# FFN weights loaded as rows of 16 KB, two chunks to a transfer, in a decoder layer on eight cores

## The diff under test

The DRAM layout of both FFN weights pairs two chunks in a row of 16 KB (the rows lie 17 KB apart). Up to group 2 of gate and up, and down to group 1, each half of a row is still a transfer of its own into one slot. From group 3 on one transfer of 2 MB loads a pair into two adjacent slots; SyncE waits until both are free, and TensorE waits for both halves on one semaphore. The last pair is loaded in three parts: a chunk and two halves of a chunk. The slots keep their places in SBUF, but those above the first 12 now have one name, "high".

```diff
-PITCH = 2304
+PITCH = CHUNK + 256
+PAIR_PITCH = 2 * CHUNK + 256
+PAIRED = 3
@@
+    def use_pairs(kind, numbers, start, each):
+        for m, n in enumerate(numbers):
+            plan.append((kind, n))
+            due[kind, n] = start + 2 * each * (m + 1)
@@
-        use("gu", range(8 * i, 8 * i + 8), FFN_START + 16 + 35 * (i - 1), 2.9)
-        use("down", range(4 * i - 4, 4 * i), FFN_START + 39 + 35 * (i - 1), 2.9)
-    use("down", range(4 * GROUPS - 4, 4 * GROUPS), FFN_START + 16 + 35 * (GROUPS - 1), 2.9)
+        gu_start, down_start = FFN_START + 16 + 35 * (i - 1), FFN_START + 39 + 35 * (i - 1)
+        if i < PAIRED:
+            use("gu", range(8 * i, 8 * i + 8), gu_start, 2.9)
+            use("down", range(4 * i - 4, 4 * i), down_start, 2.9)
+        else:
+            use_pairs("gu_pair", range(4 * i, 4 * i + 4), gu_start, 2.9)
+            use_pairs("down_pair", range(2 * i - 2, 2 * i), down_start, 2.9)
+    use_pairs("down_pair", range(2 * GROUPS - 2, 2 * GROUPS), FFN_START + 16 + 35 * (GROUPS - 1), 2.9)
@@
-        ring = sb("ring", [P, RING, CHUNK])
+        ring = sb("ring", [P, RING - 1, CHUNK])
+        with ExitStack() as above:
+            high = sb("high", [P, 12, CHUNK], stack=above)
+        sb("thirteenth", [P, CHUNK])
@@
+            if kind in halves_of:
+                each = halves_of[kind]
+                s = 2 * min(range(BRIEF // 2), key=lambda pair: max(free_at[2 * pair:2 * pair + 2]))
+                uses[s] += 1
+                place[key] = (s, s, 16 * uses[s])
+                place[each, 2 * n], place[each, 2 * n + 1] = place[key], (s + 1, s, 16 * uses[s])
+                if (each, 2 * n + 1) == ("down", LAST):
+                    uses[s + 1] += 1
+                    place[each, LAST] = (s + 1, s + 1, 16 * uses[s + 1])
+                waits = {}
+                for half in range(2):
+                    free, count = freed[holder[s + half]]
+                    waits[free.name] = max(waits.get(free.name, (0, None)), (count, free), key=lambda w: w[0])
+                    freed[each, 2 * n + half] = (chunk_used, used + half + 1)
+                    holder[s + half] = (each, 2 * n + half)
+                    free_at[s + half] = due[key] - 2.9 * (1 - half)
+                before[key] = [(free, count) for count, free in waits.values()]
+                used += 2
+                continue
@@
+                if kind in halves_of:
+                    src = source[kind][n]
+                    if place[halves_of[kind], 2 * n + 1][1] == s:
+                        home, at = (ring, s) if s < RING - 1 else (high, s - RING + 1)
+                        sp.dma_start(home[:, at:at + 2, :].rearrange("p a n -> p (a n)"), src[:, 0:2 * CHUNK])\
+                            .then_inc(loaded[s], 16)
+                    else:
+
+                        sp.dma_start(slots[s], src[:, 0:CHUNK]).then_inc(loaded[s], 16)
+                        half = CHUNK // 2
+                        sp.dma_start(slots[s + 1][:, 0:half], src[:, CHUNK:CHUNK + half]).then_inc(last_half, 16)
+                        sp.dma_start(slots[s + 1][:, half:], src[:, CHUNK + half:2 * CHUNK])\
+                            .then_inc(loaded[s + 1], 16)
+                    continue
+                if kind in ("gu", "down"):
+                    at = n % 2 * CHUNK
+                    src = source[kind + "_pair"][n // 2][:, at:at + CHUNK]
+                else:
+                    src = source[kind][n][:, 0:CHUNK]
@@
+    def pairs(t):
+
+        t = t.reshape(-1, 2, P, CHUNK).swapaxes(1, 2).reshape(-1, P, 2 * CHUNK)
+        return np.pad(t, ((0, 0), (0, 0), (0, PAIR_PITCH - 2 * CHUNK)))
```

More of the change, by code:

```diff
@@ L54, in decoder_layer @@
     T16 = OWN // TB
-    GROUPS = w_in_ffn.shape[0] // 8
+    GROUPS = w_in_ffn.shape[0] // 4
     HALF_W = HEADS * P
@@ L110, in decoder_layer @@
     for i in range(1, GROUPS):
-        use("gu", range(8 * i, 8 * i + 8), FFN_START + 16 + 35 * (i - 1), 2.9)
-        use("down", range(4 * i - 4, 4 * i), FFN_START + 39 + 35 * (i - 1), 2.9)
-    use("down", range(4 * GROUPS - 4, 4 * GROUPS), FFN_START + 16 + 35 * (GROUPS - 1), 2.9)
+        gu_start, down_start = FFN_START + 16 + 35 * (i - 1), FFN_START + 39 + 35 * (i - 1)
[6 more added lines that the diff above has]
+    use_pairs("down_pair", range(2 * GROUPS - 2, 2 * GROUPS), FFN_START + 16 + 35 * (GROUPS - 1), 2.9)
+    halves_of = {"gu_pair": "gu", "down_pair": "down"}
     source = {"wx": w_x, "xT": xT, "q": w_q, "k": w_k, "g": w_g, "xn": x_rows, "v": w_v, "out": w_out, "gates": gate_w,
-              "gu": w_in_ffn, "down": w_down}
+              "gu_pair": w_in_ffn, "down_pair": w_down}
     ctx = ExitStack()
@@ L316, in decoder_layer @@
         pool_steps = sem("pool_steps")
-        slots = [ring[:, n, :] for n in range(RING)] + [late[:, n, :] for n in range(8)]
-        slots += [wide[:, n, :, :].rearrange("p h n -> p (h n)") for n in range(2)]
-        slots.append(weights_slot[:, :])
+        slots = [ring[:, n, :] for n in range(RING - 1)] + [high[:, n, :] for n in range(12)]
         slots.append(brief_slot[:, :])
@@ L340, in decoder_layer @@
         out_8_used = by_use.index(("out", 9)) + 1
+        LAST = 4 * GROUPS - 1
         for key in plan:
             kind, n = key
+            if kind in halves_of:
[17 more added lines that the diff above has]
+                continue
             if kind in ("wx", "xT", "xn", "k", "gates"):
@@ L351, in decoder_layer @@
             uses[s] += 1
-            place[key] = (s, 16 * uses[s])
-            before[key] = freed[holder[s]] if s in holder else first_free.get(s)
+            place[key] = (s, s, 16 * uses[s])
+            before[key] = [freed[holder[s]]] if s in holder else [first_free[s]] if s in first_free else []
             holder[s] = key
@@ L363, in await_chunk @@
         def await_chunk(engine, *key):
-            s, count = place[key]
-            engine.wait_ge(loaded[s], count)
+            _, told, count = place[key]
+            engine.wait_ge(loaded[told], count)
         def until_used(engine, *key):
@@ L395, in _ @@
             for key in plan:
-                if before[key] is not None:
-                    sp.wait_ge(*before[key])
-                src = source[key[0]][key[1]][:, 0:CHUNK]
+                for free, count in before[key]:
+                    sp.wait_ge(free, count)
+                kind, n = key
                 s = place[key][0]
+                if kind in halves_of:
[16 more added lines that the diff above has]
+                    src = source[kind][n][:, 0:CHUNK]
                 if key == ("wx", 0):
@@ L411, in _ @@
                     continue
[L412 to L418, removed]
+                sp.dma_start(slots[s], src).then_inc(loaded[s], 16)
                 if key == RESID_AFTER:
@@ L1488 @@
              "w_g", "w_v", "w_out_rows", "w_in_ffn", "w_down"]
-    pieces = ("gate_w", "w_x", "w_q", "w_k", "w_g", "w_v", "w_out_rows", "w_in_ffn", "w_down", "xT", "x_rows")
-    shared = {k: chunks(v) if k in pieces else np.ascontiguousarray(v) for k, v in shared.items()}
+    pieces = ("gate_w", "w_x", "w_q", "w_k", "w_g", "w_v", "w_out_rows", "xT", "x_rows")
+    shared = {k: chunks(v) if k in pieces else pairs(v) if k in ("w_in_ffn", "w_down") else np.ascontiguousarray(v)
+              for k, v in shared.items()}
     maps = []
```

## The computation

```python
def reference(x, ...):                    # x: (1, 512, 2048) float32, D_FF = 5632
    hn = rmsnorm(x, pre_mix_norm)
    m = hybrid_mixer(hn, w_in, ...)       # 8 attention heads and 8 RG-LRU blocks
    x = x + rmsnorm(m, post_mix_norm)
    hn = rmsnorm(x, pre_ffn_norm)
    f = (jax.nn.silu(hn @ w_gate) * (hn @ w_up)) @ w_down
    return x + rmsnorm(f, post_ffn_norm)
```

## Where the time went without the edit

| | |
|---|---|
| time, median of 3 runs | 651.7 us (650.92 to 652.08) |
| profiled execution | 650.84 us, span 649.1 us |
| spans of the 8 cores | 647.1 to 649.1 us |
| TensorE matmul busy | 538.1 us, 83% |
| VectorE, ScalarE busy | 170.8 us, 169.0 us, 26% each |
| DMA, mean over the span | 321 GB/s, 208.12 MB in 29725 packets |

### Profiler output for the unedited kernel

How to read it: one execution, slowest core, us unless ns; L and a number is a source line. 1 busy time by engine, 2 the same in 40 slices (tenths; PEclk the granted TensorE clock), 3 DMA queues, 4 the chain that set the end, 5 groups by cost and what they waited for, 6 DMA issues and landing times.

```text
span 649.1 us, 6315 instructions; the slowest of 8 cores (647.1 to 649.1 us)
## 1 busy us (share of the span) xinstructions
PE 538.1 (83%) x2660; PEld 266.0 (41%) x2660; DVE 170.8 (26%) x289; ACT 169.0 (26%) x248; POOL 2.6 (0%) x13
## 2 busy tenths in 40 slices
PE   4899999999999999999999986666657665666665
PEld 3777666545786688633333321211112111111111
DVE  3797688533534722013100000000000000000001
ACT  3772988545526633302000000000000000000001
POOL 1000000000000000000000000000000000000000
PEclk9999999999999999999999999999999999999999
DMA  8999986789999999999999999999999999999994
GB/s 247 338 343 335 345 273 194 206 280 297 338 338 345 325 338 332 327 341 340 338 336 343 334 341 338 340 340 339 338 342 339 339 336 345 340 339 341 335 344 155
DMA packets 29725, 208.12 MB, mean 321 GB/s; under 512 B 3696, under 2 KB 3712, under 8 KB 4864
## 3 DMA queue, kind: packets, MB, share of 16 engines
q1 hardware_dynamic: 29264, 207.65, 95.5%
q10 hardware_dynamic: 432, 0.06, 0.1%
HBM read 207.17 MB, written 0.52 MB: 320 GB/s over the span
## 4 chain that ended last, share of the span: by engine, by line
PE 48%; DMA 45%; ACT 3%; DVE 2%; SPq 0%; issue 0%; DVEq 0%; ACTq 0%
DMA late<-w_in_ffn 22%; DMA ring<-w_in_ffn 15%; PE z_ps L707 8%; DMA ring<-w_down 5%; PE bank L602 5%; PE bank L498 4%; PE z_ps L436 4%; PE z_ps L438 4%; PE z_ps L437 4%; PE bank L436 3%; PE bank L438 3%; DMA ring<-xT 3%; PE bank L591 3%; PE bank L437 3%; PE bank L485 2%; PE bank L522 1%
## 5 line engine op out<-in xcount | busy, mean ns | idle before, releaser
L707 PE MATMUL z_ps<-ring,own 128*64 128x512 f32 x352 | 82.9, 600 | 28.9 <-DMA ring<-w_in_ffn 28.9
L707 PE MATMUL z_ps<-late,own 128*64 128x512 f32 x256 | 60.8, 601 | 19.9 <-DMA late<-w_in_ffn 19.9
L602 PE MATMUL bank<-ring,h_sb 128*64 128x512 f32 x216 | 51.4, 601 | 22.7 <-DMA ring<-w_down 22.7
L707 PEld LDWEIGHTS z_ps<-ring,own 128*64 128x64 f32 x352 | 22.9, 136 | 83.3 <-DMA ring<-w_in_ffn 43.4
L436 PE MATMUL z_ps<-act,wx_hi 128*128 128x512 f32 x96 | 40.4, 420 | 10.3 <-DVE act L1059 8.3
L1027 ACT ACTIVATE silu_sb<-z_ps 128x256 f32<-128x256 f32 x6 | 2.3, 384 | 172.5 <-PE z_ps L505 172.5
L1027 ACT ACTIVATE silu_sb<-bank 128x256 f32<-128x256 f32 x5 | 1.9, 384 | 153.1 <-PE bank L505 153.1
L707 PEld LDWEIGHTS z_ps<-late,own 128*64 128x64 f32 x256 | 16.7, 136 | 59.2 <-issue 31.1
L602 PEld LDWEIGHTS bank<-ring,h_sb 128*64 128x64 f32 x216 | 14.1, 136 | 59.4 <-DMA ring<-w_down 31.9
L437 PE MATMUL z_ps<-act,wx_hi 128*128 128x512 f32 x96 | 38.4, 400 | 0.0
L438 PE MATMUL z_ps<-act,wx_lo 128*128 128x512 f32 x96 | 38.2, 398 | 0.0
(11 more groups left out here) (231 smaller groups left out, 756.9 us busy)
## 6 DMA issues: line engine op xcount, KB each, us to landing
ring<-w_in_ffn SPq DMA_DIRECT2D x45, 1024.0 KB, 32.8
late<-w_in_ffn SPq DMA_DIRECT2D x32, 1024.0 KB, 32.5
ring<-w_down SPq DMA_DIRECT2D x27, 1024.0 KB, 33.5
ring<-w_out_rows SPq DMA_DIRECT2D x13, 1024.0 KB, 10.7
late<-w_down SPq DMA_DIRECT2D x11, 1024.0 KB, 33.4
ring<-w_q SPq DMA_DIRECT2D x8, 1024.0 KB, 27.9
ring<-w_g SPq DMA_DIRECT2D x8, 1024.0 KB, 16.0
ring<-w_k SPq DMA_DIRECT2D x8, 1024.0 KB, 9.1
```

Of the source, the lines that this page charges most:

```text
L602: mm = pe.matmul(banks[c // 2][hp * OWN:(hp + 1) * OWN, :], lhs, chunk(kind, n)[:, c * NC:(c + 1) * NC], start=first, stop=last)
L707: mm = pe.matmul(ps[hp * OWN:(hp + 1) * OWN, :], lhs[:, kt, :], chunk("gu", 8 * i + n)[:, at:at + NC], start=first and kt == 0, stop=last ...
```

## Timing with the edit

The edit hardly moved the run time (+0.47%).

The kernel after takes 655.2 us, the kernel before 652.1 us (medians of 6 runs each on one chip): ratio 1.0047, 95% interval 1.0035 to 1.0060, so it is slower by 3.1 us. One of the six runs of the kernel after fell into a slower state (696.6 us) and is left out of the ratio. Against the forecast of 650.7 us, with a range of 643.5 to 655, it lies just above the range and on the other side.

A forecast was written before the change was run, and what follows sets the result against it. The prediction took loading to bound the kernel from about 360 us on. It summed 651.7 - 1.2 (longer reads) + 0.4 (end) = 650.9 us, and stated 650.7 us, range 643.5 to 655.

The forecast's parts named there:

- the delay of an issue by one or two slots: Paired loads: needing two free slots delays issue 3 to 6 us, hidden because loads land 33 us after issue, eleven chunks.
- Loading bounds the kernel from about 360 us on: From about 360 us: sixteen DMA engines always busy at 339 to 341 GB/s; two chunks' 3.88 us TensorE work hides under 6.18.
- TensorE waits for nearly every chunk: From about 360 us: a 1 MB chunk takes 1.94 us on TensorE but 3.09 us to load.
- Longer reads give 0.4%, 1.2 us: FFN weight loading: half as many reads, each twice as long, give a small gain of 0.4%, -1.2 us.
- At the end 0.4 us: Kernel end: a pair landing at once makes TensorE up to 0.8 us late, of which 0.4 is counted.
- a rate higher by 2%: Load stage: if 8 KB reads have own cost, it loses 6.1 us, kernel 645.6; faster by over 0.2%: chance 0.40.
- The way to slower: Paired loads: sixteen engines further apart, slowest holds up each pair and the end; 3 us, 654.7 us; slower: chance 0.25.

## Looking back

### Why the prediction was wrong

The main cause of the 3.1 us is a hole in the loading at 320 to 350 us, on the cores where TensorE was granted 0.81 of its clock there. The step of the prediction that failed is the one that took the delay of an issue by one or two slots as hidden. At the switch from single to paired loads SyncE has to wait until two adjacent slots are both free, and since their holders had been placed one by one, the first pair waits for five more used chunks. On core 0 nothing was issued for 13.4 us, while all that was queued landed within 12 to 13 us; the rate fell from 341 to 279 and 272 GB/s. The four cores with this hole came to the last down chunks of group 9, the group before the last, at 631.3 us on average, the four without it at 628.4: 2.9 us, of which at most 0.5 is the low clock itself (629.7 against 629.1 us in the kernel before, which has no hole at either clock). The cores with the hole spanned 3.6 us more than before on average, the others 1.0.

Experiments on other chips bear this out. Where every core had a clock of 1.00 at 290 to 350 us, the same kernel had no hole and took 0.9996 (0.9978 to 1.0013) of the time before. With single loads, a full clock and only the issue of 24 loads made later by five used chunks, as for the pairs, there was no hole either, and the ratio was 0.9990; made later by ten, the hole was there, and it was 1.0024 (1.0013 to 1.0035). With paired loads and TensorE slowed by added work at a clock of 1.00, all eight cores had the hole, down to 123 GB/s, and cores 4 to 7 spanned 8.0 us more than in the kernel before. That taking the hole away gives the 3.1 us back, with 0.81 at 290 to 350 us, was not shown: no experiment met that state.

The rest, about 1 us of the span, is what the longer end takes beyond what the longer reads win. So the hole is the larger part, and not all of it; the split is worked out from one trace of each kernel.

Point by point:

- Loading bounds the kernel from about 360 us on and TensorE's work on a chunk is hidden: right for the time, as core 0 stayed at 339 to 344 GB/s from 360 us on. That TensorE waits for nearly every chunk from then on was read from core 5, one of the two with a clock of 1.00. On the other six cores of the kernel before it was busy without a pause until about 440 us, as here on core 0 (window, busy times, granted clock, DMA share, GB/s):

```profile
400.00:440.00 40.00, 40.00 (x160) 12.78 (x158) 2.35 (x4) 1.26 (x3) 0.00 (x0) 0.83 0.99 339
```

- A load lands 33 us after its issue, so that a delay of 3 to 6 us stays hidden: this is the step that failed. 33 us is the median of the loads at 300 to 650 us, most of which are issued when TensorE waits for loads and the queue is full. The first pair is issued at about 318 to 330 us, when TensorE is behind and most slots hold chunks that are loaded and not yet used. There the loads landed 11 to 14 us after their issue at a clock of 0.81 and 18 to 21 us at 1.00. The delay was not one or two chunks but five. Two numbers taken from the wrong stage and from a steady plan made a hidden delay out of an open one.
- Longer reads give 0.4%, 1.2 us: about right in size. The cores without a dip had the start of the last down chunks of group 9 1.1 us sooner than before (628.4 against 629.5), and on the chip without dips the kernel after had it 1.3 us sooner than single loads at the late issue times (628.3 against 629.6). On a third chip, with pairs in groups 4 to 8 only and no hole, the cores spanned 1.7 and 1.3 us less than before (the two dies, each known to about 1 us). That it is the length of the rows and not the smaller number of transfers is not shown. Of the Trainium skill, "DMA: Bandwidth & Descriptors", section "Measured (HBM→SBUF, 128 partitions, SWDGE, issued from GpSimd)", says that with both cores of an HBM domain streaming each gets about half of the domain's bandwidth, some 358 GB/s. The traces lie 4 to 6% under that figure: 338 to 344 GB/s on core 0 from 360 us on, with rows of 8 KB as of 16 KB.
- At the end 0.4 us, since TensorE gets two chunks at once: right in sign, too small. The sum reckoned with 1.94 us for a chunk at full clock. Two chunks took 4.43 or 5.61 us on core 0, at granted clocks of 0.76 to 0.81, and 3.65 at full clock. The last stage, from the start of those down chunks to the last matmul, grew from 12.7 us to 14.6 on the cores without a hole. On another chip it took 13.9 us with pairs to the end and 12.7 with single loads from group 9 on. The forecast had no term for the clock. With single loads, and TensorE alone made to wait for two chunks at once, the granted clock fell too and the cores spanned 0.6 and 1.5 us more (the two dies).
- These two about cancel. On the chip without holes 1.3 us were won by the longer reads and 1.0 given back by the longer end (13.6 against 12.6 us), and the time stayed; on the first chip, cores without a hole won 1.1 and gave back 1.9, at a lower clock.
- The ways to another outcome: a rate higher by 2% did not come. The way to slower was priced at 3 us, near the measured 3.1, but by luck: its mechanism was longer reads that leave the sixteen engines further apart, and no run looked for that. What the runs show is late issue, which the forecast had named and dismissed. Its sum gave 650.9 us, and it then stated 650.7 without a reason; that changes nothing here.

### What to carry to other kernels

A change that makes a load wait for more slots is priced at the moment of the switch, not in the steady state: hold the silence of the issuing queue against the time from issue to landing of the loads just ahead of it, on the slowest-clocked core, and look at every core: here the slowest core of the kernel before was one of two with the full clock, and the hole opened on others. When slots are to be used in adjacent pairs, begin pairing where the queue is long, or place the last single chunks so that neighbours come free together (neither was timed where the hole opens). Fewer and larger hand-overs to TensorE lengthen the last stage, by 1.2 us here; single loads for the last two groups took that back, with a change of the time too small to be settled.

### What the runs showed of the hardware

- A core that loads less can leave its rate to another, and need not. In one 10 us window core 5 moved 371 GB/s while core 4 had 238, where each has 340 otherwise; in the same window core 1 moved 342 while core 0 had 237. The kernel of this run had holes of 3.6 us of loading on average and up to 5.0, and took 1.8 us more than before.
